# Second MLP matmul as seven block products per pair of token tiles, in accumulators joined once per layer

## The edit

For 14 of a layer's 16 slabs the eight prompt tiles are taken in four pairs. A pair's two tiles, the slab's two groups of 128 channels and the two halves of 512 columns make a 2 x 2 block product, which takes seven block products with sums of blocks as factors (S1 to S4 of the squares, T1 to T4 of w2), in place of eight. VectorE makes the sums before the split into hi and lo. Each product has its own accumulator (seven of 512 columns per pair); four of the seven are read from PSUM and added by VectorE, three are copied out by ScalarE and added by GpSimd. The sample tile keeps its twelve matmuls, with one of the summed blocks of w2 (T3 has the place of the block B12). After the 14 slabs the seven accumulators of a pair are joined into the four output blocks, times the gate, plus the residual x, in the fifteenth slab; the last two slabs are done in the old way ("plain"). Outputs use four PSUM banks, not three, and two update buffers, not three. w1 and w2 have one buffer each, w2 loaded once the slab's last product is done.

```diff
-F_BANKS, UPDS = 3, 3
-H_BANK, F_BANK, MOD_BANK, H_BANKS = 6, 2, 5, 2
+F_BANKS, UPDS = 4, 2
+H_BANK, F_BANK, MOD_BANK, H_BANKS = 6, 2, 1, 2
 N_TAB = 3
 CHUNKS = (2, 3, 0, 1)
+
+PAIRS = TT // 2
+FIRST, SECOND = (0, 1, 2, 6), (3, 4, 5, 7)
+A11, A12, A22, A21, S1, S2, S4 = range(7)
+S3 = A21
+B11, B21, B22, T1, T2, B12, T4 = range(7)
+T3 = B12
+P2, P3, P4, P7, P1, P6, P5 = range(7)
+FACTORS = {P1: (A11, B11), P2: (A12, B21), P3: (S4, B22), P4: (A22, T4), P5: (S1, T1), P6: (S2, T2), P7: (S3, T3)}
+JOBS = (P1, P6, P2, P3, P7, P4, P5)
+READ, EVICTED = JOBS[0::2], JOBS[1::2]
+N_READ, N_EVICT, N_JOBS = 4 * PAIRS + 2, 3 * PAIRS, 7 * PAIRS + 2
+PLAIN = 2
+FAST = SLABS - PLAIN
+N_S = PAIRS + 1
+SUMS_T, SUMS_S = 3, (3, 4)
+N_STEPS = SUMS_T + sum(SUMS_S)
+ADDED = FAST * N_EVICT
+MQ = 2
+ORDER = ([t for pair in zip(FIRST, SECOND) for t in pair] + [SAMPLE], list(range(TT)))
+
+
+def bank_of(n):
+
+    return F_BANK + n % F_BANKS
+
...
+        self.acc = sb("acc", w, [P, PAIRS, 7, 512])
+        self.acc8 = sb("acc8", w + 56, [P, D])
...
+        self.w2_raw, self.w2_lo = both("w2", 178, [P, 7, 512])
+        self.w2_hi = sb("w2_hi", 192, [P, 7, 512], F32R)
+        self.upd = [sb(f"upd{i}", kb, [P, 512]) for i, kb in enumerate((170, 172))]
...
+            def load_x_halves(a, places):
+                for n in places:
+                    for half in range(2):
+                        if n >= 1:
+                            sp.wait_ge(a.merged, 2 * (n - 1) + half + 1)
+                        sp.dma_start(a.x_half[half][:], io["x_res"][ORDER[0][n], :, half * 512:half * 512 + 512]
+                                     ).then_inc(a.x_half_in[half], 16)
...
+            def split_s(a, s, j):
+                act.wait_ge(a.sum_ready, s * 2 + (1 if j < 3 else 2))
+                act.activation(a.s_hi[j][:], a.s_raw[j], ACT.Copy).then_inc(a.s_hi_ready, 1)
+
+            def evict(a, s, j, first):
+                for m, product in enumerate(EVICTED):
+                    n = 7 * j + JOBS.index(product)
+                    act.wait_ge(a.f_ready, s * N_JOBS + (n + 1))
+                    if first:
+                        out = a.acc[:, j, product, :]
+                    else:
+                        act.wait_ge(a.added, s * N_EVICT + (3 * j + m + 1 - UPDS))
+                        out = a.upd[(3 * j + m) % UPDS][:]
+                    act.activation(out, psum[:, bank_of(n), :], ACT.Copy).then_inc(a.evicted, 1)
+
+            def split_next_w1(a, s, i):
+                act.wait_ge(a.hid_ready, s * U + U)
+                split_w1(a, s + 1, i)
+
+            def out_evicts(a, s, first):
+                evict(a, s, 0, first)
+                if first:
+                    act.wait_ge(a.x_stored[1], 16 * (TT // 2))
+                split_s(a, s, 3)
+                split_s(a, s, PAIRS)
+                evict(a, s, 1, first)
+                split_next_w1(a, s, 0)
+                evict(a, s, 2, first)
+                split_next_w1(a, s, 1)
+                evict(a, s, 3, first)
+
+            def hidden(a, s):
+                relu(a, s, 0)
+                relu(a, s, 1)
+                split_w2(a, s)
+                relu(a, s, 2)
+                split_w2_sums(a, s)
+                relu(a, s, 3)
+                inner(a, s)
...
+            def inner(a, s):
+                for j in range(3):
+                    split_s(a, s, j)
+                relu(a, s, 4)
+                relu(a, s, 5)
...
+            def add(a, s, n):
+                part = a.acc[:, n // 3, EVICTED[n % 3], :]
+                pool.wait_ge(a.evicted, s * N_EVICT + (n + 1))
+                pool.wait_ge(a.added, s * N_EVICT + (n + 1) - N_EVICT)
+                pool.tensor_tensor(part, part, a.upd[n % UPDS][:], ALU.add).then_inc(a.added, 1)
+
+            def join(a):
+                pool.wait_ge(a.added, ADDED)
+                pool.wait_ge(a.read, FAST * N_READ)
+                for j in range(PAIRS):
+                    for n, (out, x) in enumerate(((P2, P1), (P6, P1), (P4, P7), (P4, P6))):
+                        if n == 3:
+                            pool.wait_ge(a.joined, 4 * j + 3)
+                        pool.tensor_tensor(a.acc[:, j, out, :], a.acc[:, j, out, :], a.acc[:, j, x, :], ALU.add
+                                           ).then_inc(a.joined, 1)
+
+            def plain_add(a, n):
+                v = n % V
+                part = a.rows(ORDER[n // V][v // 2])[:, (v % 2) * 512:(v % 2) * 512 + 512]
+                pool.wait_ge(a.upd_ready, n + 1)
+                if n < V:
+                    pool.wait_ge(a.merged, v + 1)
+                else:
+                    pool.wait_ge(a.added, ADDED + V)
+                pool.tensor_tensor(part, part, a.upd[n % UPDS][:], ALU.add).then_inc(a.added, 1)
...
+            def w2_sums(a, s, step):
+                w = a.w2_raw
+                dve.wait_ge(a.w2_in, s * 64 + 64)
+                step.run(dve.tensor_tensor(w[:, T1, :], w[:, B12, :], w[:, B11, :], ALU.subtract))
+                step.then(dve.tensor_tensor(w[:, T3, :], w[:, B12, :], w[:, B22, :], ALU.subtract))
+                step.run(dve.tensor_tensor(w[:, T2, :], w[:, B22, :], w[:, T1, :], ALU.subtract))
+                dve.tensor_tensor(w[:, T4, :], w[:, B21, :], w[:, T2, :], ALU.subtract).then_inc(a.t_ready, 1)
...
+            def s_sums(a, s, x, units, step, x8=None):
+                dve.wait_ge(a.sq_ready, s * U + units)
+                step.run(dve.tensor_tensor(x(S1), x(A21), x(A22), ALU.add))
+                step.then(dve.tensor_tensor(x(S3), x(A21), x(A11), ALU.subtract))
+                if x8 is not None:
+                    step.then(dve.tensor_tensor(x8[:, 2, :], x8[:, 0, :], x8[:, 1, :], ALU.add))
+                step.run(dve.tensor_tensor(x(S2), x(S1), x(A11), ALU.subtract))
+                dve.tensor_tensor(x(S4), x(A12), x(S2), ALU.subtract).then_inc(a.sum_ready, 1)
...
+            def read(a, s, j, first):
+                for m, product in enumerate(READ):
+                    n = 7 * j + JOBS.index(product)
+                    acc, bank = a.acc[:, j, product, :], psum[:, bank_of(n), :]
+                    dve.wait_ge(a.f_ready, s * N_JOBS + (n + 1))
+                    if first:
+                        dve.tensor_copy(acc, bank).then_inc(a.read, 1)
+                    else:
+                        dve.wait_ge(a.read, s * N_READ + (4 * j + m + 1 - N_READ))
+                        dve.tensor_tensor(acc, acc, bank, ALU.add).then_inc(a.read, 1)
...
+            def merge(a, step, j):
+                if j == 0:
+                    dve.wait_ge(a.gates_in, 16 * (1 + NB))
+                    dve.wait_ge(a.read, FAST * N_READ)
+                acc = a.acc8[:] if j == PAIRS else a.acc[:, j, 0:4, :].rearrange("p (t a) n -> p t (a n)", t=2)
+                if j < PAIRS:
+                    dve.wait_ge(a.joined, 4 * j + 4)
+                    step.run(dve.tensor_tensor(a.acc[:, j, P5, :], a.acc[:, j, P5, :], a.acc[:, j, P6, :], ALU.add))
+                    rest = a.acc[:, j, P3:P7 + 1:P7 - P3, :]
+                    step.run(dve.tensor_tensor(rest, rest, a.acc[:, j, P5:P5 + 1, :].to_broadcast([P, 2, 512]), ALU.add))
+                    gate = a.gates[0][:].unsqueeze(1).to_broadcast([P, 2, D])
+                else:
+                    gate = a.gates[1][:]
+                step.run(dve.tensor_tensor(acc, acc, gate, ALU.mult))
+                for n in range(2 * j, min(2 * j + 2, TT)):
+                    for half in range(2):
+                        part = a.rows(ORDER[0][n])[:, half * 512:half * 512 + 512]
+                        dve.wait_ge(a.x_half_in[half], 16 * (n + 1))
+                        dve.tensor_tensor(part, part, a.x_half[half][:], ALU.add).then_inc(a.merged, 1)
...
+            def hidden(a, s, step):
+                square(a, s, 0)
+                square(a, s, 1)
+                w2_sums(a, s, step)
+                split_w2(a, s, 0, slice(0, T1))
+                square(a, s, 2)
+                split_w2(a, s, 1, slice(T1, 7))
+                square(a, s, 3)
+                inner(a, s, step)
+
+            def inner(a, s, step):
+                sums_012(a, s, step)
+                for j in range(3):
+                    split_s(a, s, j)
+                square(a, s, 4)
+                square(a, s, 5)
+
+            def outputs(a, s, step, first):
+                sums_3(a, s, step)
+                read(a, s, 0, first)
+                split_s(a, s, 3)
+                split_s(a, s, PAIRS)
+                read(a, s, 1, first)
+                split_w1(a, s + 1, 0)
+                read(a, s, 2, first)
+                split_w1(a, s + 1, 1)
+                read(a, s, 3, first)
+                read_8(a, s, first)
+                if a.makes_mod:
+                    finish_mod(a, s)
+
+            def plain_hidden(a, s, between):
+                square(a, s, 0)
+                square(a, s, 1)
+                split_w2(a, s, 0, slice(0, T1), False)
```

(166 more changed lines are left out.)

451 lines of the change are left out of this document (245 added, 206 removed).

## What the kernel has to compute

```python
def sq_relu_ffn(h, w1, w2):
    return jnp.square(jax.nn.relu(h @ w1)) @ w2          # D_MODEL = 1024, D_FF = 4096
...
    x_p = x_p + gt2_p[:, None, :] * f_p                  # 1024 tokens
    x_s = x_s + gt2_s[:, None, :] * f_s                  # 8 x 16 tokens
```

## Baseline

| | before |
|---|---|
| time, median of 3 runs (lowest to highest) | 3046.95 us (3044.53 to 3049.07) |
| the profiled execution: its own time, its span | 3041.4 us, 3039.7 us |
| TensorE matmul busy, weight load busy | 93%, 83% |
| VectorE, ScalarE, GpSimd busy | 53%, 29%, 37% |
| mean granted TensorE clock | 0.975 |

### Profiler output for the unedited kernel

How to read it: one execution, slowest core, us unless ns; L and a number is a source line. 1 busy time by engine, 2 the same in 40 slices (tenths; PEclk the granted TensorE clock), 3 DMA queues, 4 the chain that set the end, 5 groups by cost and what they waited for, 6 DMA issues and landing times.

```text
span 3039.7 us, 47545 instructions
## 1 busy us (share of the span) xinstructions
PE 2835.4 (93%) x16238; PEld 2521.6 (83%) x16238; DVE 1600.2 (53%) x2720; ACT 878.9 (29%) x2007; POOL 1114.0 (37%) x1028
## 2 busy tenths in 40 slices
PE   7787888689996999999999999999999999999999
PEld 4766767588885888989898997888889998989898
DVE  4476676545554645455555556323565545454544
ACT  3255555334442221111111122323221111112121
POOL 1112101046661035454544546100015445453636
PEclk9899999889997999999999999999999999999999
DMA  5212111231215352212121214314551111111111
GB/s 211 87 59 85 60 41 68 73 91 63 66 46 180 126 180 72 80 63 88 61 90 61 90 61 144 109 42 124 174 188 48 41 41 41 41 41 41 41 41 62
DMA packets 111469, 252.66 MB, mean 83 GB/s; under 512 B 14756, under 2 KB 64836, under 8 KB 108040
## 3 DMA queue, kind: packets, MB, share of 16 engines
q1 hardware_dynamic: 107608, 238.47, 23.3%
q0 software_dynamic: 3760, 12.98, 1.3%
HBM read 220.73 MB, written 30.68 MB: 83 GB/s over the span
## 4 chain that ended last, share of the span: by engine, by line
PE 58%; issue 5%; DMA 2%; POOL 2%; DVE 1%; SPq 1%; ACT 0%; POOLq 0%; DVEq 0%; ACTq 0%
PE psum L102 19%; PE psum L104 19%; PE psum L103 19%; POOL half_acc L2230 1%; DMA half_raw<-in_w 1%; PE psum L149 1%; PE psum L2635 1%; SPq L126 1%; DMA half_w_raw<-in_w_o 0%; DMA gate_raw<-in_cm_w_in 0%; PE psum L2646 0%; DVE half_w_lo L2288 0%; PE psum L2609 0%; PE psum L2540 0%; DMA half_m<-scratch_mixT 0%
## 5 line engine op out<-in xcount | busy, mean ns | idle before, releaser
L2230 POOL TENSOR_TENSOR half_acc<-half_acc,half_upd 128x512 f32<-128x512 f32 x576 | 806.5, 1437 | 824.2 <-DVE half_upd L2355 765.0
L2355 DVE TENSOR_TENSOR half_upd<-psum,half_gates 128x512 f32<-128x512 f32 x576 | 392.7, 688 | 265.8 <-PE psum L104 231.6
L102 PE MATMUL psum<-half_hT_hi,half_w_hi 128*128 128x384 f32 x1536 | 513.7, 334 | 0.0
L104 PE MATMUL psum<-half_hT_hi,half_w_lo 128*128 128x384 f32 x1536 | 513.5, 334 | 0.0
L103 PE MATMUL psum<-half_hT_lo,half_w_hi 128*128 128x384 f32 x1536 | 513.3, 334 | 0.0
L102 PE MATMUL psum<-half_w_hi,half_s_hi 128*128 128x512 f32 x1152 | 453.0, 393 | 9.6 <-DVE half_s_lo L2348 5.1
L103 PE MATMUL psum<-half_w_lo,half_s_hi 128*128 128x512 f32 x1152 | 449.8, 390 | 0.0
L104 PE MATMUL psum<-half_w_hi,half_s_lo 128*128 128x512 f32 x1152 | 449.4, 390 | 0.0
L2342 DVE TENSOR_TENSOR half_sq<-half_relu 128x384 f32<-128x384 f32 x192 | 106.8, 556 | 486.9 <-ACT half_relu L2028 486.7
L102 PEld LDWEIGHTS psum<-half_hT_hi,half_w_hi 128*128 128x128 f32 x1536 | 288.3, 188 | 1.2
L103 PEld LDWEIGHTS psum<-half_hT_lo,half_w_hi 128*128 128x128 f32 x1536 | 288.3, 188 | 1.2
(11 more groups left out here) (354 smaller groups left out, 5116.3 us busy)
## 6 DMA issues: line engine op xcount, KB each, us to landing
half_raw<-in_w SPq DMA_DIRECT2D x128, 512.0 KB, 4.8
half_mod_w<-in_ada_w_ffn SPq DMA_DIRECT2D x32, 768.0 KB, 4.3
patt_mod_w<-in_ada_w_att SPq DMA_DIRECT2D x16, 1024.0 KB, 4.9
half_m<-scratch_mixT SPq DMA_DIRECT2D x18, 512.0 KB, 5.0
scratch_x_res<-half_x SPq DMA_DIRECT2D x18, 512.0 KB, 2.6
half_acc<-scratch_x_res SPq DMA_DIRECT2D x6, 1536.0 KB, 12.3
satt_lT_raw<-in_cacheT SPq DMA_DIRECT2D x32, 256.0 KB, 3.0
satt_l_raw<-in_cache POOLq DMA_DIRECT2D x32, 256.0 KB, 3.0
```

The source lines that it names most:

```text
L102: pe.matmul(out, a_hi, b_hi, start=first, stop=False)
L104: return pe.matmul(out, a_lo, b_hi, start=False, stop=last)
L2230: pool.tensor_tensor(part, part, a.upd[:, v % UPDS, :], ALU.add).then_inc(a.added, 1)
L2355: dve.tensor_tensor(a.upd[:, v % UPDS, :], psum[:, F_BANK + v % F_BANKS, :], a.gates[:, int(t == SAMPLE), half * 512:half * 512 + 512], AL ...
```

## On the chip

Slower: a run takes 4.5% more time than it did.

The kernel with the change takes 3181.9 us (median of 4, 3180.17 to 3186.24), before 3045.74 us on the same chip: a ratio of 1.0454, 95% interval 1.0429 to 1.0478. It is slower by 136 us, where 3022 us was predicted. The profiled execution has a span of 3178.5 us, 138.8 us more than before. The mean granted TensorE clock is 0.956, before 0.975.

The account below looks back on a forecast made before the run. The prediction took TensorE to bound the kernel where the change acts: 3047 - 75 saved + 34 slab waits + 28 join and merge waits = 3034, less about 12 for overlap, gave 3022 us, range 2982 to 3075.

Parts of the forecast that it names:

- The saving per slab (2.7 us, 75 in all): Seven products in place of eight take 12 wide matmuls out of a slab, in 28 of 32 slabs: 75 us less.
- Fits on average, but not everywhere: VectorE, 35 of 46.5 us busy per slab, still delays TensorE at accumulator reads and splits: 1.2 us a slab, 34 in all.
- undisturbed times: VectorE's new sums and splits in a slab, priced at 0.55 us for 384 elements and 0.69 us for 512.
- one figure for both: TensorE's waiting for VectorE in the slabs of both layers, put at 1.2 us a slab.
- The waiting behind the join and the merge: Once per layer, join and merge stand largely ahead of VectorE's squares, splits and output reads: 14 us a layer, 28 us.
- The price of VectorE's own work (8 us per pair): Merging the joined accumulators, once per layer, takes about 8 us of VectorE per pair.
- The 12 us that the prediction took off its sum for overlap: Both waits were taken high; overlap with idle VectorE time should return about 12 us, so 3034 became 3022.
- The prediction's way to the slower side: VectorE delays each output stage by 2.5 us and the merging slab by 20 us a layer: 3082 us; slower 0.29.

## Looking back

### Why the prediction was wrong

**The outcome.** The change made the kernel slower by 136 us (3181.9 against 3045.7) since TensorE, which set the time before, now waits for VectorE. Its saved matmuls are there, 12 in 252 per slab, but the gaps cost more. The largest single cause is that in layer 1 VectorE reads the products too late for four PSUM banks: with six banks in that layer alone the kernel took 3097.8 us, 84 us less. A good part of this lateness comes from GpSimd: with its additions cut to 8 columns and four banks kept, the kernel took 3122.6 us. These are two ways at the same gaps and do not add. The second cause is the joining of the seven accumulators once per layer: done on 8 columns it gave 57 us. The third, the modulation weights of layer 0's last two slabs, gave 21 us when their later loads were left out. With six banks, the short join and no later loads the time was 3037.7 us, in a kernel that no longer computes the whole.

**The saving per slab (2.7 us, 75 in all) was right.** Wide matmuls of 512 columns follow each other by 0.227 us before, where the prediction had 0.224, and again with six banks. With six banks a slab of layer 1 takes 47.3 us against 49.5 before, 2.2 less, with the rest in small gaps.

**"Fits on average, but not everywhere" was right, and the price put on it was the step that failed.** 1.2 us a slab were taken, 34 us in all. Measured in layer 1: 49.5 - 2.7 = 46.8 us without waits, and 52.9 with them, so 6.1 us a slab, some 86 us over its 14 slabs. Of these 4.2 us are TensorE's waits for VectorE's reads, and two things stand behind their size. First, VectorE's operations were priced at their undisturbed times (0.55 us for 384 columns). In layer 1 a sum of 128 columns took 1.35 us and a split of 384 columns 1.62 us when a GpSimd addition ran; with these additions cut to 8 columns they took 0.29 and 0.55, the waits fell to 1.3 us a slab and the slab to 49.2 us. Second, there are three to four such gaps in a slab, of 0.5 to 1.9 us; two banks more, which hold 1.36 us of matmuls, closed nearly all of them (0.2 us a slab left). A gap can also lengthen the next: in one slab VectorE waited 0.56 and 0.70 us for TensorE between two gaps, and so came later to its next splits. How much this adds was not measured; by the lengths of the gaps it is at most 0.5 us a slab.

**The price of a gap beyond its own length was not in the forecast.** With four banks the same matmuls of layer 1's slabs kept TensorE busy for 1.6 us a slab more than with six. About 0.9 us of it is the clock: the mean granted clock in these slabs was 0.98 with four banks and 1.00 with six (and before the change), and at the lower level, 1.2 GHz, wide matmuls came every 0.43 us in place of 0.227. In the last two slabs, where TensorE stood for 17 to 20 us at a time, the mean clock was 0.83 in layer 0 and 0.88 in layer 1, and TensorE's busy time grew by 13.8 and 7.6 us for the same number of products. In the run with six banks, the short join and no later loads 6.5 and 3.3 us of these were left.

**Layer 0 was different, and the forecast had one figure for both.** There the slab fell from 51.5 to 50.8 us, with 0.5 us of waits a slab. Its modulation matmuls stand ahead of each pair's products, which gives VectorE time; the sum of 128 columns took 0.29 us. In return they are issued in four parts (16 matmuls each) rather than two (32 each), and each break of the stream of wide matmuls costs: one part puts some 0.8 us between two wide matmuls, and the next two come 0.34 and 0.24 us apart rather than 0.227. 46.8 us of other matmuls and 0.5 us of waits leave 3.5 us for four parts, before 51.5 - 49.5 = 2.0 us for two. So about 1.5 of the 2.7 us went there. This is worked out from the traces and was not tried by itself.

**The waiting behind the join and the merge was mis-sized most in proportion.** 14 us per layer were taken; the last two slabs became 37 us longer in layer 1 and 66.5 us in layer 0. The price of VectorE's own work (8 us per pair) was nearly right: later pairs took 7 to 8 us of work and 2 us of waits for residual halves, which are loaded only when the one before has been merged. Only the first pair took 13 to 15 us, while GpSimd's join ran beside it (its operation of 2048 columns 3.26 us, later 2.29). What failed is the overlap: three of the four merges stand on VectorE ahead of squares and splits of the same slab, and TensorE stands behind them. It waits 17.2 us for the first split and 12.2 us for the reads in layer 1, and works more slowly after it. On 8 columns, waits kept, these slabs lose 27 us in each layer. The 12 us that the prediction took off its sum for overlap had no row behind them, and did not come.

**Not in the forecast at all: layer 0's end.** A fourth bank for products was had by moving the modulation's accumulator to bank 1, which the transposes of the next stage use; they now wait for the finished modulation (8.4 us, the same wait is there at 9.8 us with the loads gone). And the buffer for the modulation weights is half as large, so a slab has four loads rather than two, each waiting its turn in one queue. With only the first load left in each of layer 0's last two slabs 21 us are gained. Moving only one such load forward took the kernel to 3176.5 us, with 2.2 us of the gain in the slabs concerned: its wait of 11.7 us was replaced by one for VectorE. Of the 66.5 us that layer 0's last two slabs grew, the runs account for 27 (the joining) and 14.5 (the loads). The other 25, in which lie the waits of 8.4 us for the modulation and 7.2 us for the transposes' copies (2.7 before) and some of the lower clock, were not taken apart.

**The sum with the measured terms.** 75 us saved, 28 us more in layer 0's new slabs (2.0 each), 86 in layer 1's (6.1 each) and 104 in the four last slabs give +143 us, near the measured +136. The prediction's way to the slower side had the right mechanism, 2.5 us a slab and 20 us a layer, 3082 us, and was itself too low.

### What to carry to other kernels

When work is taken from the engine that sets the time and given to one that has room on average, count the buffers between them at each late point of the order, and price a gap above its own length: here 1.36 us of extra PSUM slack at three to four gaps took 5.6 us out of a 53 us slab, 4.0 of waits and 1.6 of matmuls that had run more slowly around them. Price VectorE operations with two inputs in SBUF at what they take beside GpSimd's additions (here 1.35 and 1.62 us rather than 0.29 and 0.55). A once-per-layer epilogue would better stand behind what the limiting engine waits for than ahead of it; that order was not tried here. And before a product-saving scheme is judged, give it every PSUM bank that is free in that stage.

### What the runs showed of the hardware that was not expected

A VectorE operation with both inputs in SBUF takes far longer when it meets a GpSimd addition: 293 ns became 1347 for 128 columns and 552 became 1623 for 384. All 22 of these operations began 0.07 to 0.11 us after a GpSimd addition of 1.3 us had. An operation with one input in PSUM (0.68 us for 512 columns) is the same in both runs. The Trainium skill, page "SBUF — State Buffer", section "SBUF: two separate sides", states that such an operation and a GpSimd one that reads SBUF lock a shared port pair for a whole instruction and that the later one blocks. By that rule the loss is up to one GpSimd addition and does not grow with the columns; the trace agrees, with 1.05 and 1.07 us lost.

TensorE's granted clock fell in a stage with short gaps only. In layer 1's slabs gaps of 1.6 and 1.9 us came each slab, and every second slab had 3.4 us at 1.2 GHz, begun about 1 us after a gap of 1.9 us; before the change, and with six banks, the same slabs ran at 2.4 GHz throughout, and so they did with GpSimd's additions on 8 columns.
